# Pads that put the fp32 operands of TensorE in the same phase of 128 bytes as its other operands

## The chip, the cores and the metric
The kernel runs on one core of a Trainium2 chip. The metric is the device time of one execution in microseconds. SBUF has 128 partitions, and every tile below takes the same bytes in each of them; "place" is a tile's first byte within a partition.

## The reference
Two residual layers over x of 1024 tokens by 1024 features, float32.

- Layer 0, a pooling mixer: `h = rms_norm(x)`, `[u, gate] = h @ w_in` (2048 + 2048 features); for four feature groups `diff = window_mean(u) - u` with windows 2, 4, 8, 16; `mixed = (diff @ w_group) * scale`; `x = x + (mixed * silu(gate)) @ w_out`.
- Layer 1, attention: `h = rms_norm(x)`, projections to q, k, v for three groups of 8 heads of 128 and to a gate. q and k are normalised per head and rotated. Each query sees 64 keys on either side at distance 1, 4 or 16 by group; the three outputs are merged with their softmax denominators, multiplied by `silu(gate)` and go through `w_out` onto x.

## The kernel before
The large products keep float32's precision with three matmuls in place of one: each operand is split into a high part of type fp32r and the rest, and `three()` issues high x high (L616), high x low (L617) and low x high (L618) into one sum in PSUM. The moving operand is 512 columns wide, or 256 in the first twelve quarter jobs; the stationary one is always 128 by 128.

- Layer 0 works on transposed x (hTh, hTl: features by tokens) in jobs of order U and G (input products: w stationary, hT moving), M (w stationary, diff moving) and O (zh, zl stationary, w moving).
- Layer 1 goes in 6 chunks (a group of 4 heads), each with K, V and Q parts of 8 token blocks, after the third chunk of each half a G and a Z part. A block of K, V, Q or G is `project()`: 24 matmuls with hT stationary and w moving. A block of Z is `project_out()`: 24 matmuls with yTh, yTl stationary and w moving.
- Between them stand fp32 matmuls without a split: `transpose_x` (L629, from bufU and bufS in turn), `transpose_qk` (L801, qn), `transpose_y` (L789, vv) and `transpose_p` (L820, pp), where ident is the moving operand; `scores` (L811, qT stationary, kT moving); `values` (L833, pt stationary, vv moving). The profile counts each matmul of scores and of values as two.
- Attention of a Q block runs two blocks later, within another block's 24 matmuls: after 12 of them and after 24. The order of TensorE's instructions is written out; there is no scheduler.

Weights come by DMA on SP's queue into raw, ACT makes the high part (`split_hi`) and DVE (`split_lo`) the low part in a ring of slots w0 (4 slots) or w1 (6).

The tiles are laid one behind the other in the order of their declarations (L136 to L200); a tile takes a multiple of 32 bytes, and tiles of an inner `ExitStack` give their room back when it closes, so l0 and l1 begin at the same place, and so do qn and yTh, qT and yTl, kT and xb. Places in bytes, counted from the first tile, `lead` (a pad of 24 floats):

```
hTh   96      rows of 4352 (KD + 1 of them)
hTl   39264
gap   78432   (a pad of 8 floats)
raw   78464
ident 86656
zero, neg_half, edge, pscale, ss, var, rstd  87168 to 87648
l0: diff 87648   w0 120416  zh 153184  zl 161376  bufU 202336  bufS 206496
l1: w1 87648     yTh and qn 155616     yTl and qT 159712
    pp 172992    pt 175040  vv 177088  kT 193472  (rows of 4608)
```

A slot of w is 8192 bytes, its low half 4096 behind the high one. A token block or a head is 512 bytes, and SIDE tokens are 256.

Of the kernel before, what the change touches and what calls it, by code (L numbers as in the profile page):

```python
# [18 lines left out]
F32 = mybir.dt.float32  # L19
# [6 lines left out]
P = 128  # L26
# [11 lines left out]
def encoder_program(nc, x, pool_norm, pool_w_in, pool_w_group, pool_scale, pool_w_out, att_norm, att_w_in,  # L38
# [85 lines left out]
    with ctx:  # L124
        def sb(name, shape, dt, stack=ctx):
            return stack.enter_context(nc.sbuf_tensor(name, shape, dt))
# [15 lines left out]
        hTl = sb("hTl", [P, KD + 1, TPAD], F32R)  # L142
        gap = sb("gap", [P, 8], F32)
        raw = sb("raw", [P, RAW, 1024], F32)
        ident = sb("ident", [P, P], F32)
        zero = sb("zero", [P, 1], F32)
        neg_half = sb("neg_half", [P, 4], F32)
        edge = sb("edge", [P, NG, 2, 8], F32)
# [15 lines left out]
        with ExitStack() as l1:  # L164
            w1 = sb("w1", [P, R1, 2, 1024], F32R, l1)
            ub = sb("ub", [P, 4, HALF * HD], F32, l1)
            mask0 = sb("mask0", [P, 3, 256], F32, l1)
            mask1 = sb("mask1", [P, 2, 256], F32, l1)
            mask2 = sb("mask2", [P, P], F32, l1)
            cosb = sb("cosb", [P, 2, TB, ROPE], F32, l1)  # L170
            sinb = sb("sinb", [P, 2, TB, ROPE], F32, l1)
            wrow = sb("wrow", [P, 2 * NA, ROPE], F32, l1)
            wcol = sb("wcol", [P, 32], F32, l1)[:, 0:2 * NA]
            with ExitStack() as lq:
                qn = sb("qn", [P, 2, HALF * HD], F32, lq)
                qT = sb("qT", [P, 2, HALF, P], F32, lq)
            yTh = sb("yTh", [P, 2, HALF, P], F32R, l1)
            yTl = sb("yTl", [P, 2, HALF, P], F32R, l1)
            with ExitStack() as lc:
                hold = sb("hold", [P, 2, HALF * HD], F32, lc)  # L180
                cosw = sb("cosw", [P, TB, ROPE], F32, lc)
                sinw = sb("sinw", [P, TB, ROPE], F32, lc)
            gate = sb("gate", [P, 3, HALF * HD], F32, l1)
            ropeA = sb("ropeA", [P, HALF, ROPE], F32, l1)
            ropeB = sb("ropeB", [P, HALF, ROPE], F32, l1)
            qss = sb("qss", [P, HALF], F32, l1)
            qvar = sb("qvar", [P, HALF], F32, l1)
            qrstd = sb("qrstd", [P, HALF], F32, l1)
            stat = sb("stat", [P, NA, TB, 2, HALF], F32, l1)
            st0 = sb("st0", [P, TB, 2, HALF], F32, l1)  # L190
            fac = sb("fac", [P, NA, TB, HALF], F32, l1)
            fden = sb("fden", [P, NA, TB, HALF], F32, l1)
            fmin = sb("fmin", [P, TB, HALF], F32, l1)
            pp = sb("pp", [P, 2, 256], F32, l1)
            pt = sb("pt", [P, 2, 256], F32, l1)
            vv = sb("vv", [P, TB, HALF * HD], F32, l1)
            with ExitStack() as lk:
                kT = sb("kT", [P, HALF, KW], F32, lk)
            with ExitStack() as lx:
                xb = sb("xb", [P, 4, D], F32, lx)  # L200
# [1350 lines left out]
```

## Time and profile before

| | us |
|---|---|
| median of 3 runs | 1852.31 (1852.21 to 1852.32) |
| profiled execution | 1851.51 |
| its span, first to last instruction | 1849.5 |
| TensorE busy (matmul) | 1825.0 |
| TensorE busy (weight load) | 1538.9 |
| DVE, ACT, POOL busy | 872.4, 545.5, 153.5 |

PE is TensorE's matmul, PEld its weight load, which overlaps it. Matmuls are pipelined: the next one starts before the one ahead has ended, so a duration is longer than the distance between two starts. Times in rows of a timeline are us from the start of the span.

### The profile page before, as it was taken

What the parts mean: (1) busy time and instruction counts of PE and PEld (TensorE: products, weight loads), DVE (VectorE), ACT (ScalarE), POOL (GpSimd) and SP (SyncE); (2) the same over time, 40 slices, a digit from 0 to 9 for tenths busy, and PEclk for the clock granted to TensorE, in tenths of its full rate; (3) what the DMA queues carried; (4) which work ended last, traced back from release to release, by engine and by line L of the source; (5) the groups of instructions that cost most, each with busy time, mean ns of one, the idle gap of its engine ahead of it and who ended that gap; (6) DMA issues with size and microseconds to landing.
All of it is one profiled execution on the core that took longest, in us unless ns stands there. A gap on an engine that the chain in (4) does not pass through costs nothing.

```text
span 1849.5 us, 22876 instructions
## 1 busy us (share of the span) xinstructions
PE 1825.0 (99%) x8976; PEld 1538.9 (83%) x8976; DVE 872.4 (47%) x1727; ACT 545.5 (29%) x975; POOL 153.5 (8%) x236
## 2 busy tenths in 40 slices
PE   7999999999999999999999999999999999999999
PEld 7888888888888787888889888888878888888877
DVE  5534533633564543454156425523584415532575
ACT  4311211121221423343235424322421223422420
POOL 1000000000000410111012101101100101110100
PEclk9999999999999999999999999999999999999999
DMA  5211111111111421111111111111155111111234
GB/s 172 58 37 55 57 46 46 46 54 39 57 46 57 136 62 60 35 63 53 46 41 53 47 46 46 58 46 46 58 171 171 47 46 41 52 56 35 69 126 148
DMA packets 90506, 121.54 MB, mean 66 GB/s; under 512 B 14369, under 2 KB 52129, under 8 KB 90401
## 3 DMA queue, kind: packets, MB, share of 16 engines
q1 hardware_dynamic: 74304, 85.90, 15.4%
q10 hardware_dynamic: 16096, 34.19, 5.2%
q8 instruction: 72, 1.18, 0.3%
q14 instruction: 34, 0.27, 0.0%
HBM read 99.04 MB, written 21.04 MB: 65 GB/s over the span
## 4 chain that ended last, share of the span: by engine, by line
PE 95%; DVE 3%; ACT 1%; DMA 1%; issue 0%; POOL 0%; ACTq 0%; DVEq 0%; POOLq 0%
PE pair L616 28%; PE pair L618 27%; PE pair L617 27%; PE pair L833 4%; PE pair L811 4%; PE pair L801 2%; PE pair L820 2%; PE pair L629 1%; DVE w L880 0%; DMA xs<-in_x_dram 0%; DVE xs L887 0%; PE pair L789 0%; DVE hTl L894 0%; DVE ub L1119 0%; DVE bufS L902 0%
## 5 line engine op out<-in xcount | busy, mean ns | idle before, releaser
L616 PE MATMUL pair<-w,hTh 128*128 128x512 f32 x1280 | 515.5, 403 | 2.3 <-DVE w L880 1.5
L618 PE MATMUL pair<-w,hTl 128*128 128x512 f32 x1280 | 500.7, 391 | 0.0
L617 PE MATMUL pair<-w,hTh 128*128 128x512 f32 x1280 | 499.4, 390 | 0.0
L618 PEld LDWEIGHTS pair<-w,hTl 128*128 128x128 f32 x1280 | 244.3, 191 | 50.7
L616 PEld LDWEIGHTS pair<-w,hTh 128*128 128x128 f32 x1280 | 244.7, 191 | 46.7 <-DVE w L880 1.9
L617 PEld LDWEIGHTS pair<-w,hTh 128*128 128x128 f32 x1280 | 245.0, 191 | 43.8
L880 DVE TENSOR_TENSOR w<-raw,w 128x1024 fp32r<-128x1024 f32 x140 | 169.2, 1221 | 219.1 <-ACT w L1211 218.2
L616 PE MATMUL pair<-hTh,w 128*128 128x512 f32 (+1 forms) x560 | 209.3, 374 | 2.4 <-DVE hTl L894 2.4
L617 PE MATMUL pair<-hTl,w 128*128 128x512 f32 (+1 forms) x560 | 208.6, 372 | 0.0
L618 PE MATMUL pair<-hTh,w 128*128 128x512 f32 (+1 forms) x560 | 208.6, 372 | 0.0
L1211 ACT ACTIVATE w<-raw 128x1024 fp32r<-128x1024 f32 x144 | 149.9, 1052 | 144.7 <-PE pair L618 141.3
L1368 ACT ACTIVATE pp<-pp,stat 128x256 f32<-128x256 f32 (+1 forms) x192 | 89.3, 466 | 239.8 <-DVE stat L1077 239.8
L1046 DVE TENSOR_REDUCE qss<-qn 128x4 f32<-128x512 f32 x96 | 65.8, 685 | 158.3 <-ACT qn L1333 157.9
L616 PEld LDWEIGHTS pair<-hTh,w 128*128 128x128 f32 x560 | 106.5, 190 | 20.9 <-DVE hTl L894 2.8
L617 PEld LDWEIGHTS pair<-hTl,w 128*128 128x128 f32 x560 | 106.5, 190 | 18.1
L618 PEld LDWEIGHTS pair<-hTh,w 128*128 128x128 f32 x560 | 106.4, 190 | 18.0
L1077 DVE CUSTOM_DVE_ANT_0 pp<-pair,mask 128x256 f32<-128x256 f32 (+1 forms) x192 | 65.8, 377 | 111.2 <-PE pair L820 103.3
L887 DVE TENSOR_TENSOR xs<-pair,xs 128x1024 f32<-128x1024 f32 x64 | 77.4, 1222 | 85.0 <-PE pair L618 84.5
L606 POOL TENSOR_SCALAR qvar<-qss 128x4 f32<-128x4 f32 x96 | 26.1, 272 | 963.6 <-DVE qss L1046 963.6
L616 PE MATMUL pair<-w,zh 128*128 128x512 f32 x256 | 100.1, 391 | 0.5 <-DVE xs L887 0.5
L618 PE MATMUL pair<-w,zl 128*128 128x512 f32 x256 | 99.6, 389 | 0.0
L617 PE MATMUL pair<-w,zh 128*128 128x512 f32 x256 | 99.6, 389 | 0.0
(117 smaller groups left out, 2197.4 us busy)
## 6 DMA issues: line engine op xcount, KB each, us to landing
raw<-in_att_w_in_dram SPq DMA_DIRECT2D x80, 512.0 KB, 3.6
raw<-in_pool_w_in_dram SPq DMA_DIRECT2D x32, 512.0 KB, 4.2
raw<-in_pool_w_out_dram SPq DMA_DIRECT2D x16, 512.0 KB, 3.4
u_spill<-ub ACTq DMA_DIRECT2D x32, 256.0 KB, 2.3
ub<-u_spill SPq DMA_DIRECT2D x32, 256.0 KB, 3.6
xb<-x_spill ACTq DMA_DIRECT2D x16, 512.0 KB, 4.0
xs<-in_x_dram ACTq DMA_DIRECT2D x8, 512.0 KB, 5.4
raw<-in_pool_w_group_dram SPq DMA_DIRECT2D x8, 512.0 KB, 3.5
```

The costliest lines, as they stand in the source:

```text
L616: nc.tensor.matmul(out, lh, rh, start=first, stop=False)
L617: nc.tensor.matmul(out, lh, rl, start=False, stop=False)
L618: return nc.tensor.matmul(out, ll, rh, start=False, stop=last)
L801: last = nc.tensor.transpose(bank(2)[:, P * h:P * h + P], qn[:, n % 2, P * h:P * h + P], ident[:, :])
L811: nc.tensor.matmul(bank(5 + n % 2)[:, 0:key_count(group(c))].rearrange("p (v c) -> p v c", c=P), qT[:, b % 2, h, :], keys(group(c), b, h), ...
L833: last = nc.tensor.matmul(bank(7)[:, P * h:P * h + P], pt[:, n % 2, P * i:P * i + P], vv[:, v, HD * h:HD * h + HD], start=(i == 0), stop=( ...
L880: nc.vector.tensor_tensor(lo_view(u), raw[:, u % RAW, :], hi_view(u).bitcast(F32), ALU.subtract).then_inc(w_lo, 1)
L887: nc.vector.tensor_tensor(xs[:, tb, :], pair[pair_of[("O", g, po, tb)]][:, :], xs[:, tb, :], ALU.add).then_inc(o_added, 1)
L1046: nc.vector.tensor_reduce(qss[:, :], x4, AX_X, ALU.add).then_inc(qss_done, 1)
L1077: nc.vector.tensor_tensor_reduce(pp[:, n % 2, 0:kn], bank(5 + n % 2)[:, 0:kn], mask_of(g, b), -SCALE, 3e38, ALU.add, ALU.min, stat[:, g, b ...
L1211: nc.scalar.activation(hi_view(u), raw[:, u % RAW, :], ACT.Copy).then_inc(w_hi, 1)
L1368: nc.scalar.activation(pp[:, n % 2, 0:kn], pp[:, n % 2, 0:kn], ACT.Exp, bias=stat[:, g, b, 0, h:h + 1], scale=-1.0, accum_out=stat[:, g, b ...
```

## The change
Three tiles that nothing reads or writes are declared: 24 floats ahead of ident, 8 floats behind it, and 8 floats ahead of pp. All else is as before; tiles declared behind a pad are moved by it.

```diff
         raw = sb("raw", [P, RAW, 1024], F32)
+        ident_lead = sb("ident_lead", [P, 24], F32)
         ident = sb("ident", [P, P], F32)
+        ident_gap = sb("ident_gap", [P, 8], F32)
         zero = sb("zero", [P, 1], F32)
...
             fmin = sb("fmin", [P, TB, HALF], F32, l1)
+            rows_lead = sb("rows_lead", [P, 8], F32, l1)
             pp = sb("pp", [P, 2, 256], F32, l1)
             pt = sb("pt", [P, 2, 256], F32, l1)
             vv = sb("vv", [P, TB, HALF * HD], F32, l1)
```

## Rows read from the trace of the kernel before

**Rows 1.** The page, busy time by engine and granted clock in 40 slices.
```profile
PE 1825.0 (99%) x8976; PEld 1538.9 (83%) x8976; DVE 872.4 (47%) x1727; ACT 545.5 (29%) x975; POOL 153.5 (8%) x236
...
PEclk9999999999999999999999999999999999999999
```

**Rows 2.** The page, chain that ended last, by line.
```profile
PE pair L616 28%; PE pair L618 27%; PE pair L617 27%; PE pair L833 4%; PE pair L811 4%; PE pair L801 2%; PE pair L820 2%; PE pair L629 1%; DVE w L880 0%; DMA xs<-in_x_dram 0%; DVE xs L887 0%; PE pair L789 0%; DVE hTl L894 0%; DVE ub L1119 0%; DVE bufS L902 0%
```

**Rows 3.** Waits of TensorE, longest first: total us, times, longest.
```profile
PE pair L629 <- DVE bufU L902: 8.8, 1, 8.8
```

**Rows 4.** Timeline, input jobs of layer 0: start us, duration us, instruction.
```profile
288.62 0.39 PE L617 MATMUL pair<-diff,w 128*128 128x512 f32 x1
...
299.95 0.39 PE L616 MATMUL pair<-hTh,w 128*128 128x512 f32 x1
```

**Rows 5.** Timeline, projections of layer 1, a V part.
```profile
1060.03 0.39 PE L618 MATMUL pair<-w,hTl 128*128 128x512 f32 x1
...
1069.55 0.39 PE L618 MATMUL pair<-w,hTl 128*128 128x512 f32 x1
```

**Rows 6.** Timeline, quarter jobs of layer 0.
```profile
29.75 0.28 PE L618 MATMUL pair<-hTh,w 128*128 128x256 f32 x1
...
31.91 0.28 PE L618 MATMUL pair<-hTh,w 128*128 128x256 f32 x1
```

**Rows 7.** Timeline, output projection of layer 1, one block from transposes to transposes.
```profile
1388.78 0.60 PE L789 MATMUL pair<-ident,vv 128*128 128x128 f32 x4
1389.13 0.47 PE L616 MATMUL pair<-w,yTh 128*128 128x512 f32 x1
1389.44 0.39 PE L617 MATMUL pair<-w,yTh 128*128 128x512 f32 x1
...
1394.57 0.39 PE L618 MATMUL pair<-w,yTl 128*128 128x512 f32 x1
1394.80 0.60 PE L789 MATMUL pair<-ident,vv 128*128 128x128 f32 x4
```

**Rows 8.** Timeline, a G block behind transposes of vv.
```profile
1362.14 0.47 PE L616 MATMUL pair<-w,hTh 128*128 128x512 f32 x1
1362.45 0.39 PE L617 MATMUL pair<-w,hTh 128*128 128x512 f32 x1
...
1367.46 0.39 PE L618 MATMUL pair<-w,hTl 128*128 128x512 f32 x1
```

**Rows 9.** Groups of matmuls by line and operands: busy us, mean ns | idle before.
```profile
L617 PE MATMUL pair<-w,hTh 128*128 128x512 f32 x1280 | 499.4, 390 | 0.0
L617 PE MATMUL pair<-hTl,w 128*128 128x512 f32 x464 | 180.5, 389 | 0.0
L617 PE MATMUL pair<-w,zh 128*128 128x512 f32 x256 | 99.6, 389 | 0.0
L833 PE MATMUL pair<-vv,pt 128*128 128x128 f32 x640 | 87.1, 275 | 0.0
L801 PE MATMUL pair<-ident,qn 128*128 128x128 f32 x384 | 57.6, 272 | 0.0
L820 PE MATMUL pair<-ident,pp 128*128 128x128 f32 x320 | 50.6, 273 | 0.0
L617 PE MATMUL pair<-w,yTh 128*128 128x512 f32 x128 | 50.5, 395 | 0.0
L629 PE MATMUL pair<-ident,bufS 128*128 128x128 f32 x64 | 9.2, 292 | 2.0 <-DVE bufS L902 1.5 <-DVE hTl L894 0.5
L629 PE MATMUL pair<-ident,bufU 128*128 128x128 f32 x64 | 9.2, 292 | 9.1 <-DVE bufU L902 8.8 <-DVE hTl L894 0.3
```

**Rows 10.** Timeline, a K part, from transposes to transposes with 24 matmuls between.
```profile
852.29 0.60 PE L801 MATMUL pair<-ident,qn 128*128 128x128 f32 x4
...
858.22 0.60 PE L801 MATMUL pair<-ident,qn 128*128 128x128 f32 x4
```

**Rows 11.** Timeline, with attention, from transposes to scores with 12 matmuls between.
```profile
757.30 0.60 PE L801 MATMUL pair<-ident,qn 128*128 128x128 f32 x4
...
760.48 1.03 PE L811 MATMUL pair<-kT,qT 128*128 128x256 f32 x4
```

## The prediction, made before the changed kernel ran
> **What bounds the kernel now.** I read the page first. TensorE is busy for 1825.0 of 1849.5 us, and the granted clock is 9 or more tenths in all 40 slices [rows 1]: the reader sees one engine without a hole, at the 2.4 GHz level throughout. The chain of waits says the same: the three matmuls of `three()` (L616 to L618) and the fp32 matmuls hold almost all of it [rows 2], and the longest wait of TensorE for anyone is 8.8 us, once, at the start [rows 3]. So nothing is to be won or lost in a wait. What counts is the distance from one matmul's start to the next, its pitch. I take it from the timeline, by the first and the last start of a stretch and the number of steps between them, and not from the durations, since matmuls overlap (389 ns long, 227 ns apart).
>
> - w stationary, hT or diff moving (input jobs of layer 0): 288.62 to 299.95 in 50 steps, 226.6 ns [rows 4].
> - hT stationary, w moving (projections of layer 1): 1060.03 to 1069.55 in 42 steps, 226.7 ns [rows 5].
> - The same with 256 columns: 29.75 to 31.91 in 18 steps, 120.0 ns [rows 6]. So 256 columns cost 106.7 ns and 13.3 ns are fixed.
> - yT stationary, w moving (output projection of layer 1): 1389.44 to 1394.57 in 22 steps, 233.2 ns [rows 7].
>
> The last one is the odd one: 6.6 ns more, half of the fixed 13.3. It is not the stage. Just before it, hT matmuls follow the same four transposes of vv, and the first step after them takes 0.31 us in both; then 22 steps take 5.01 us with hT [rows 8] and 5.13 us with yT [rows 7]. The grouped rows agree: 389 ns with hT moving and with zh, 395 with yT, on the same w ring and the same 128x512 shape [rows 9]. (hT stationary has 390, since it holds some slower steps behind each batch of transposes.)
>
> **What the tiles' places say.** From the table of places: hTh 96, hTl 39264, diff and w1 87648, w0 120416, zh 153184, yTh 155616. All of them leave 96 when divided by 128. Divided by 256, all leave 96 but yTh (and yTl), which leaves 224. Every step inside these tiles (512 bytes for a block or head, 4352 for a row of hT, 256 for SIDE, 1024 to 8192 in w) is a whole number of 256s, so each pair keeps its relation. The pairs that run at 226.7 ns stand a whole number of 256 bytes apart, and rows of hT that differ by 4352 = 17 x 256 show that nothing above 256 matters. The one pair at 233.2 stands an odd number of 128s apart. I read that as: what counts for a stationary and a moving fp32r operand is their distance in 256 bytes, not in 128.
>
> **The change, part by part.**
> 1. ident goes from phase 0 to 96, pp, pt, vv and kT from 64 to 96; these are all fp32 operands. Transposes already show no dependence on the stationary operand's phase: qn (96) 272 ns, pp (64) 273, bufS (32) and bufU (96) 292 each [rows 9]. With phase 64 on both sides the values' matmuls take 275 ns. If the 2 to 3 ns above a transpose were phase, 640 x 2.5 ns = 1.6 us would go; if instead ident at 0 were what makes a transpose 272, 896 transposes (384 + 320 + 64 + 128) would pay 2.5 ns each, 2.2 us. I take 0, by the four equal transposes, and keep -1.6 and +2.2.
> 2. The two pads around ident are 96 + 32 = 128 bytes. Everything declared after them moves by 128: w0, w1, diff, zh, yT, qn, qT. Their phase in 128 stays. hTh and hTl stand before ident and do not move. So w against zh and diff, and w against yT, keep their distances; **w against hTh and hTl changes from a whole number of 256 bytes to an odd number of 128s**, the relation that yT has today. This edit, which looks like nothing, is the one I charge.
>  - Input jobs: 3 x 464 = 1392 matmuls x 6.6 ns = 9.2 us. The 288 with 256 columns, by the same 6.6, 1.9 us. Together 11.1.
>  - Projections, 3 x 1280 = 3840 matmuls, in three kinds of stretch. Six chunks have 7 gaps each of 24 matmuls between batches of transposes alone: 42 gaps. Such a period takes 5.93 us with hT (852.29 to 858.22) [rows 10] and 6.02 with yT (1388.78 to 1394.80) [rows 7]: 0.09 more, 3.8 us. The 48 steps with attention hold 96 runs of 12; one takes 3.18 us from its transposes on [rows 11]; yT has no such run, so the bounds are 0 and 12 x 6.6 = 0.08 us. I take 0.05, somewhat above half of the 24-run's 0.09, since these runs settle early: 4.8 us. The other 3840 - 1008 - 1152 = 1680 run long: x 6.6 = 11.1 us. Together 19.7.
>  - Sum 30.8 us. Nothing hides it: TensorE has no idle time that could take it up. A slower TensorE only makes DVE's and ACT's work (47 and 29% of the span [rows 1]) easier to hide.
> 3. The small tiles, masks and xb move too; only DVE, ACT and DMA touch them, and these are not on the path [rows 2].
>
> The profiled execution took 1851.51 us, 2.0 above its span, and the median of the runs is 1852.31, so 0.8 more than the profiled one. A difference of pitch carries over whole: 1852.3 + 30.8 = **1883 us**, 1.7% slower. If only the role seen with yT (w moving) counted, it would be +19.7; if only the other, +11.1, 1863. At most all 5520 matmuls pay 6.6 (36.4 us) and the transposes 2.2: 1891. The forecast's own range is 1863 to 1891.
>
> The Trainium skill says otherwise ("TensorE: Matmul & The Clock Gate", section "Step-by-step: what each phase is for"): TensorE reads SBUF through two independent ports, one for the streaming operand and one for the weight load. By that the places of the two operands cannot matter to each other, part 2 costs nothing, and the time stays at 1852. The trace does not bear it out fully: rows 7 and 8 differ by 0.12 us in 22 steps where only the stationary tile differs.
>
> **The rivals.**
> - *Nothing changes.* The relation that counts is the phase in 128 bytes, or none at all, and yT is slow for another reason, such as its two halves lying 4096 bytes apart as those of w do. For it: only one tile is off, so the 256 is read from one case; zh and hT are laid out in longer rows than yT. Against it: the same transposes, the same first step, then a different pitch [rows 7, 8]. Time: 1852.3 with -1.6 to +2.2 from part 1, so 1850.5 to 1854.5. That the change does not quite do what it says belongs here: bufS stays at phase 32, but it is read by 64 transposes only.
> - *Faster.* One mechanism: how a batch of fp32 work ends sets where the next run of fp32r matmuls starts against the weight loads. From transposes to the next fp32 batch, 24 matmuls take 5.93 us [rows 10] and 12 take 3.18 [rows 11]; the 12 between are 2.75, 0.03 over 12 x 226.7, so a long run settles later. If with one phase each run started settled, 0.03 us would go in 42 long runs and, as an estimate, half of that in 96 short ones, 2.7 us, and the values' 1.6 on top: 1848.0. It decides if the place of a fp32 operand sets that start. Against it: the transposes of vv (64) and qn (96) lead to the same settling. It can only win if part 2 costs nothing.
> - *Only one role pays*, 1863 or 1872: a slower case too, within the forecast's range.
>
> **How the numbers follow.** Times that differ by 0.2% (3.7 us) can be told from no change. Forecast (slower, both roles or one) 0.60; nothing 0.28; faster 0.12. The edges of part 1 move a little between neighbours: faster by over 0.2% 0.11, within 0.2% 0.28, slower 0.61. The range takes in nothing and the forecast: 1849 to 1891.
>
> **What would show it.** Right: the pitch of hT with w near 233 in both layers, in the same kind of rows; zh and diff at 226.7 and yT at 233.2 as before; the durations of L616 to L618 with hT near 395; TensorE's count and waits unchanged. Wrong: hT with w still at 226.7. If then the time is the same, the 128-byte reading holds or place does not matter; if yT has moved to 226.7 as well, the place counts by itself and not the distance. Pitches of transposes and values off by over 2 ns would show that part 1 is not nothing.

## The result and the profile after

The changed kernel takes 1876.47 us (median of 4 runs, 1875.87 to 1877.07), the one before 1852.26 us beside it: ratio 1.0132, 95% interval 1.0116 to 1.0148, slower by 24.2 us. The profiled execution took 1876.31 us, its span 1874.4. Three lines were added, so `three()` is at L619 to L621 now.

The first line of the page: the same number of instructions, TensorE's matmuls busy for 25.9 us more, every other engine within 0.5 us of [rows 1].

```profile
PE 1850.9 (99%) x8976; PEld 1538.8 (82%) x8976; DVE 872.9 (47%) x1727; ACT 545.6 (29%) x975; POOL 153.4 (8%) x236
```

The groups of matmuls by operands (busy us, mean ns). Against [rows 9] the hT groups went from 389 or 390 to 395 ns, in either role. zh and yT stayed, and so did the fp32 transposes, whose ident and pp are what the change was about.

```profile
L620 PE MATMUL pair<-w,hTh 128*128 128x512 f32 x1280 | 505.4, 395 | 0.0
L620 PE MATMUL pair<-hTl,w 128*128 128x512 f32 x464 | 183.2, 395 | 0.0
L620 PE MATMUL pair<-w,zh 128*128 128x512 f32 x256 | 99.6, 389 | 0.0
L804 PE MATMUL pair<-ident,qn 128*128 128x128 f32 x384 | 57.5, 272 | 0.0
L823 PE MATMUL pair<-ident,pp 128*128 128x128 f32 x320 | 50.6, 273 | 0.0
L620 PE MATMUL pair<-w,yTh 128*128 128x512 f32 x128 | 50.5, 395 | 0.0
```

The timeline (start us, duration us), in the order of [rows 4 to 8, 10, 11]: input jobs, a V part, quarter jobs, a yT block, the G block behind the transposes of vv, a K part, a run with attention.

```profile
297.05 0.39 PE L621 MATMUL pair<-hTh,w 128*128 128x512 f32 x1
...
304.05 0.39 PE L621 MATMUL pair<-hTh,w 128*128 128x512 f32 x1
...
1074.63 0.39 PE L621 MATMUL pair<-w,hTl 128*128 128x512 f32 x1
...
1084.43 0.39 PE L621 MATMUL pair<-w,hTl 128*128 128x512 f32 x1
...
29.60 0.28 PE L621 MATMUL pair<-hTh,w 128*128 128x256 f32 x1
...
31.73 0.28 PE L621 MATMUL pair<-hTh,w 128*128 128x256 f32 x1
...
1407.81 0.60 PE L792 MATMUL pair<-ident,vv 128*128 128x128 f32 x4
...
1413.83 0.60 PE L792 MATMUL pair<-ident,vv 128*128 128x128 f32 x4
...
1381.92 0.39 PE L620 MATMUL pair<-w,hTh 128*128 128x512 f32 x1
...
1387.05 0.40 PE L621 MATMUL pair<-w,hTl 128*128 128x512 f32 x1
...
864.18 0.60 PE L804 MATMUL pair<-ident,qn 128*128 128x128 f32 x4
...
870.21 0.27 PE L804 MATMUL pair<-ident,qn 128*128 128x128 f32 x1
...
768.31 0.60 PE L804 MATMUL pair<-ident,qn 128*128 128x128 f32 x4
...
771.54 0.38 PE L814 MATMUL pair<-kT,qT 128*128 128x256 f32 x1
```

- Input jobs: 30 steps in 7.00 us, 233.3 ns (226.6 before).
- V part: 42 steps in 9.80 us, 233.3 ns (226.7).
- Quarter jobs: 18 steps in 2.13 us, 118 ns (120.0). These did not get slower.
- A yT block from transposes to transposes: 6.02 us, as before.
- The 22 steps of hT behind vv: 5.13 us (5.01 before), the very figure that yT had.
- A K part's period: 6.03 us (5.93). A run of 12: 3.23 us (3.18).

### The profile page after: what moved, and what is told of

The parts are those of the page before. It is cut to its first block, busy times and chain, and to the rows that moved or that the text cites. A ratio compares the mean times of both kernels' runs of the same rounds, so it can differ in the third digit from the quotient of the medians.

```text
span 1874.4 us, 22876 instructions
## 1 busy us (share of the span) xinstructions
PE 1850.9 (99%) x8976; PEld 1538.8 (82%) x8976; DVE 872.9 (47%) x1727; ACT 545.6 (29%) x975; POOL 153.4 (8%) x236
## 4 chain that ended last, share of the span: by engine, by line
PE 93%; DVE 4%; ACT 1%; issue 1%; DMA 1%; POOL 0%; ACTq 0%; SPq 0%; DVEq 0%; POOLq 0%
PE pair L619 27%; PE pair L621 27%; PE pair L620 27%; PE pair L836 4%; PE pair L814 4%; PE pair L804 2%; PE pair L823 2%; DVE ub L1122 1%; PE pair L632 1%; DVE w L883 0%; ACT w L1214 0%; DVE vv L1125 0%; DVE vv L1124 0%; DVE vv L1123 0%; DMA xs<-in_x_dram 0%
## 5 line engine op out<-in xcount | busy, mean ns | idle before, releaser
L619 PE MATMUL pair<-w,hTh 128*128 128x512 f32 x1280 | 520.1, 406 | 2.2 <-DVE w L883 1.4
L621 PE MATMUL pair<-w,hTl 128*128 128x512 f32 x1280 | 505.8, 395 | 0.0
L620 PE MATMUL pair<-w,hTh 128*128 128x512 f32 x1280 | 505.4, 395 | 0.0
L621 PEld LDWEIGHTS pair<-w,hTl 128*128 128x128 f32 x1280 | 244.5, 191 | 55.7
L619 PEld LDWEIGHTS pair<-w,hTh 128*128 128x128 f32 x1280 | 244.8, 191 | 51.7 <-DVE w L883 1.8
L619 PE MATMUL pair<-hTh,w 128*128 128x512 f32 (+1 forms) x560 | 211.9, 378 | 2.4 <-DVE hTl L897 2.4
L621 PE MATMUL pair<-hTh,w 128*128 128x512 f32 (+1 forms) x560 | 211.2, 377 | 0.0
L619 PEld LDWEIGHTS pair<-hTh,w 128*128 128x128 f32 x560 | 106.2, 190 | 23.6 <-DVE hTl L897 2.8
L621 PEld LDWEIGHTS pair<-hTh,w 128*128 128x128 f32 x560 | 106.2, 190 | 21.1
L619 PE MATMUL pair<-w,zh 128*128 128x512 f32 x256 | 100.1, 391 | 0.5 <-DVE xs L890 0.5
L621 PE MATMUL pair<-w,zl 128*128 128x512 f32 x256 | 99.7, 389 | 0.0
```

The costliest lines, as they stand in the source:

```text
L619: nc.tensor.matmul(out, lh, rh, start=first, stop=False)
L620: nc.tensor.matmul(out, lh, rl, start=False, stop=False)
L621: return nc.tensor.matmul(out, ll, rh, start=False, stop=last)
```

## The experiments

Below, d is the place of the moving operand less that of the stationary one, what is left of it when divided by 256. In the kernel before d is 0 for every pair with w but yT's, where it is 128 (84 matmuls with spread-out columns are an exception, told of further down). The theory going in: d = 128 costs what yT pays. Rivals: the new phase of the fp32 operands is what costs; an operand's place by itself costs, not the distance; only one of the two roles pays. Some expectations name a place in 256 by a count from the first byte of the partition, in which `lead` begins at 128; the table of places counts from `lead`. A 96 in one count is a 224 in the other. Distances are the same in both.

**The fp32 operands' phase alone.** Both pads of the change, but w keeps its distance to hT.

```diff
-        ident_gap = sb("ident_gap", [P, 8], F32)
+        ident_gap = sb("ident_gap", [P, 40], F32)
```

> The pads around ident are 96 + 160 = 256 bytes in place of 96 + 32, so ident, pp, pt, vv and kT have phase 96 as in the change, and w keeps a whole number of 256 bytes to hT. Distance in 256: as the kernel before, 1850.5 to 1854.5 us, hT with w at 226.7 ns. Rival, the fp32 operands' new phase is what costs: as the changed kernel, about 1876, hT with w at 233.

1853.01 us against 1851.17 beside it, ratio 1.0007, interval 0.9998 to 1.0016. The V part's timeline:

```profile
1061.30 0.39 PE L621 MATMUL pair<-w,hTl 128*128 128x512 f32 x1
...
1070.82 0.39 PE L621 MATMUL pair<-w,hTl 128*128 128x512 f32 x1
```

42 steps in 9.52 us, 226.7 ns, as expected. The fp32 phases are not the loss (0.16% at most by the interval), and no gain either.

**The 128 bytes alone.** The kernel before with one pad; no tile changes its phase in 128.

```diff
         ident = sb("ident", [P, P], F32)
+        ident_gap = sb("ident_gap", [P, 32], F32)
```

> The kernel before with one pad of 128 bytes behind ident: no operand changes its phase in 128, all tiles from zero on move by 128 against hT. Distance in 256: 1876 us within 2, hT with w at 233 ns, zh and diff with w at 227, yT with w at 233. Rival, only the fp32 operands' phase matters: 1852. Rival, place by itself: yT would change, since it moves from 96 to 224 in 256 as hT has it: 227 for it.

1874.56 us, one run, against 1851.17 beside it: 23.4 more. The groups, one line lower in the file:

```profile
L618 PE MATMUL pair<-w,hTh 128*128 128x512 f32 x1280 | 505.7, 395 | 0.0
L618 PE MATMUL pair<-hTl,w 128*128 128x512 f32 x464 | 183.3, 395 | 0.0
L618 PE MATMUL pair<-w,zh 128*128 128x512 f32 x256 | 99.8, 390 | 0.0
L618 PE MATMUL pair<-w,yTh 128*128 128x512 f32 x128 | 50.5, 395 | 0.0
```

All but 0.8 us of the loss is there without a single operand of TensorE entering a new phase in 128. The small rest is not explained: hT and w stand at the very places that they have in the changed kernel, yet the 42 steps of the V part take 9.76 us here (232.4 ns) and 9.80 there. yT has moved by 128 with w and is as slow as ever at its new place, so its old place was not the reason.

**Place or distance.** Everything moved by 128, and everything by 32.

```diff
-        lead = sb("lead", [P, 24], F32)
+        lead = sb("lead", [P, 56], F32)
```

> The kernel before with the first pad 128 bytes longer: every tile moves by 128, all distances stay. Distance in 256: 1852 us within 1, every pitch as before. Rival, the place by itself: hT, zh and diff with w would go to 233 ns and the time to 1876 or more, and yT with w to 227.

1853.69 us, one run, 0.7 above the upper end of what was expected. The pitch below is unchanged, and single runs of the kernel before beside it went up to 1853.62. In the other kernel the pad has 32 floats:

> The kernel before with the first pad 32 bytes longer: every tile moves by 32, so hT, w, zh and diff begin at phase 0 in 128 and all distances stay. Distance alone: 1852 us within 1, pitch 226.7 ns. Rival: the fixed 13.3 ns of a matmul (226.7 for 512 columns, 120.0 for 256) is one more piece of 128 bytes that an operand at phase 96 touches; then the pitch goes to about 213 to 216 ns and the time down by about 6768 x 11 ns = 74 us, to some 1778.

1851.04 us. The V part of the first, then of the second:

```profile
1062.20 0.39 PE L618 MATMUL pair<-w,hTl 128*128 128x512 f32 x1
...
1071.72 0.39 PE L618 MATMUL pair<-w,hTl 128*128 128x512 f32 x1
```

```profile
1059.47 0.39 PE L618 MATMUL pair<-w,hTl 128*128 128x512 f32 x1
...
1068.99 0.39 PE L618 MATMUL pair<-w,hTl 128*128 128x512 f32 x1
```

Both 42 steps in 9.52 us, 226.7 ns. So the place itself does nothing; the distance does. The hope that operands at phase 0 lose the fixed 13.3 ns fell: that part is the same at both phases.

**One role.** A pad in layer 0's area alone moves w0, diff and zh, while w1 stays.

```diff
+            l0_lead = sb("l0_lead", [P, 32], F32, l0)
             diff = sb("diff", [P, 2, GB, T], F32R, l0)
```

> The kernel before with a pad of 128 bytes ahead of diff, in layer 0's area alone: w0, diff and zh move together against hT, layer 1 stays. Distance in 256, both roles: input jobs 1392 x 6.6 ns = 9 us more, 1861 us; U and G pitch 233 ns, M and O 227, projections 227. Rival, only a moving w pays: 1852.

1860.04 us against 1851.74, 8.3 more (9 expected):

```profile
L618 PE MATMUL pair<-w,hTh 128*128 128x512 f32 x1280 | 499.3, 390 | 0.0
L618 PE MATMUL pair<-hTl,w 128*128 128x512 f32 x464 | 183.2, 395 | 0.0
L618 PE MATMUL pair<-w,zh 128*128 128x512 f32 x256 | 99.7, 389 | 0.0
```

The jobs in which hT moves pay, the projections (first row) don't. With the V part of the changed kernel, where w moves and pays, both roles count, and their shares separate.

**The other way round: mend yT.**

```diff
-            wcol = sb("wcol", [P, 32], F32, l1)[:, 0:2 * NA]
+            wcol = sb("wcol", [P, 64], F32, l1)[:, 0:2 * NA]
```

> The kernel before with the pad inside wcol 128 bytes longer, so that yT stands a whole number of 256 bytes from w; hT, zh and diff are left alone. Distance in 256: yT with w at about 227 ns in place of 233, 384 matmuls x 6 ns = 2.3 us less, 1849 to 1850 us. Rival, yT is slow for another reason (its halves 4096 bytes apart as those of w): 233 ns and no change.

1850.55 us against 1851.74, ratio 0.9994, interval 0.9985 to 1.0003: half of the 2.3 us that were expected, and too small to tell from none by the time. (The pad also moves the fp32 tiles behind wcol by 128; their transposes keep 272 and 273 ns.) The trace shows the pitch of yT itself:

```profile
1389.99 0.39 PE L617 MATMUL pair<-w,yTh 128*128 128x512 f32 x1
...
1395.00 0.39 PE L618 MATMUL pair<-w,yTl 128*128 128x512 f32 x1
```

22 steps in 5.01 us, what hT took in [rows 8]; with yT 128 off it was 5.13 [rows 7]. The 4096 bytes between yT's halves are still there, so they were not it.

**Other distances.** The pad behind ident with 16, 48, 8 and 24 floats. Since w stands on either side of the subtraction, each kernel gives two distances.

> The kernel before with a pad of 64 bytes behind ident: w stands 64 bytes past a whole number of 256 from hT, so the two differ in phase of 128. If only whole pieces of 128 count, w reaches into one more of them at phase 32 than hT at 96, and the pitch lies between 227 and 240 ns: 1852 to 1885 us. If only the bit of 128 counts, it depends on the bytes: place 96 + 64 = 160 has hT's bit inverted, 1876. Rival, phase in 128 does not matter at all: 1852.

> The same with 192 bytes, 64 short of a whole 256 the other way: if the cost follows the distance to the next whole number of 256, the same time as with 64 bytes; if a shift later and one earlier differ, the order of the two reads counts. Between 1852 and 1885 us.

> w 32 bytes past a whole number of 256 from hT. Theory: the pitch follows the place of the moving operand less that of the stationary one, in 256: 0 gives 226.7 ns, 64 gives 229, 128 gives 233.2, 192 gives 233.4, in both roles. So projections (32) near 228 and U and G (224) between 227 and 233, most likely 230; time 1855 to 1864 us. Rival, a distance just off 0 frees part of the fixed 13.3 ns: a pitch under 226 in one of the roles, and under 1852 us.

> w 96 bytes past a whole number of 256 from hT, at place 64 in 256. Theory: projections (96) between 229 and 233 ns, U and G (160) at about 233.3; 1866 to 1876 us. Rival, cost by the bit of 128 alone, with nothing in between: one of them at 226.7.

The times, one run each, were 1866.34, 1873.16, 1877.25 and 1880.45 us. The last two lie outside what was expected (1855 to 1864 and 1866 to 1876). Input jobs (24 steps) and V part (42 steps) with 64 bytes, then with 192:

```profile
300.93 0.39 PE L619 MATMUL pair<-hTh,w 128*128 128x512 f32 x1
...
306.53 0.39 PE L619 MATMUL pair<-hTh,w 128*128 128x512 f32 x1
...
1071.50 0.39 PE L619 MATMUL pair<-w,hTl 128*128 128x512 f32 x1
...
1081.11 0.39 PE L619 MATMUL pair<-w,hTl 128*128 128x512 f32 x1
```

```profile
299.02 0.39 PE L619 MATMUL pair<-hTh,w 128*128 128x512 f32 x1
...
304.51 0.39 PE L619 MATMUL pair<-hTh,w 128*128 128x512 f32 x1
...
1070.91 0.40 PE L619 MATMUL pair<-w,hTl 128*128 128x512 f32 x1
...
1080.71 0.40 PE L619 MATMUL pair<-w,hTl 128*128 128x512 f32 x1
```

The V part with 32 bytes, then the input jobs with 96:

```profile
1074.99 0.39 PE L619 MATMUL pair<-w,hTl 128*128 128x512 f32 x1
...
1084.80 0.39 PE L619 MATMUL pair<-w,hTl 128*128 128x512 f32 x1
...
301.64 0.39 PE L619 MATMUL pair<-hTh,w 128*128 128x512 f32 x1
...
307.26 0.39 PE L619 MATMUL pair<-hTh,w 128*128 128x512 f32 x1
```

All pitches in ns, from stretches of 24 or 30 steps (hT moving) and 42 steps (w moving). Starts are read to 0.01 us, so differences of 0.4 ns and less mean nothing:

| d | hT moving, w stationary | w moving, hT stationary |
|---|---|---|
| 0 | 226.6 | 226.7 |
| 32 | | 233.6 (9.81 us) |
| 64 | 228.8 (5.49 us) | 228.8 (9.61 us) |
| 96 | | 233.3 (9.80 us) |
| 128 | 233.3 (7.00 us) | 233.3 (9.80 us) |
| 160 | 234.2 (5.62 us) | |
| 192 | 233.3 (5.60 us) | 233.3 (9.80 us) |
| 224 | 233.3 (5.60 us) | |

My picture of a cost that grows with d fell: 32 bytes cost as much as 128. What stands is simpler. Of the distances tried, d = 0 is the one good one, d = 64 costs a third, and any other costs 6.6 to 7.5 ns in these stretches. In the kernel with 64 bytes the jobs with hT moving (d = 192) pay in full and the V part (d = 64) a third; in the kernel with 192 bytes it is the other way round. So it is the difference, with its sign, that counts.

**All operands but ident and bufS at one place in 256**: the pads of the first experiment and the one in wcol together. The expectation forgets ident. By the table of places and the pads it stands at 224 in 256 where hT, w, yT, qn and pp stand at 96, so the transposes have d = 128 here.

```diff
-        ident_gap = sb("ident_gap", [P, 8], F32)
+        ident_gap = sb("ident_gap", [P, 40], F32)
...
-            wcol = sb("wcol", [P, 32], F32, l1)[:, 0:2 * NA]
+            wcol = sb("wcol", [P, 64], F32, l1)[:, 0:2 * NA]
```

> The pads around ident are 256 bytes and the pad within wcol 128 more: all operands of TensorE but bufS are at one place in 256. Theory: yT with w at 227 as in the kernel with that pad alone, the fp32 operands cost nothing and win nothing: 1849.5 to 1852 us. Rival, one phase for all fp32 operands brings the runs behind them to their settled pitch at once: 1846 to 1848.

1851.21 us against 1851.86, ratio 0.9998, interval 0.9989 to 1.0007. It wins nothing that the time can show. No version beat the kernel before clear of its noise; the one with yT mended alone is the lowest.

**One operand of three.** hTl alone moved by 128, with the pad made up for behind it.

```diff
+        low_lead = sb("low_lead", [P, 32], F32)
         with ExitStack() as spare:
             squares = sb("squares", [P, D], F32, spare)
         hTl = sb("hTl", [P, KD + 1, TPAD], F32R)
-        gap = sb("gap", [P, 8], F32)
+        gap = sb("gap", [P, 40], F32)
```

> The kernel before with 128 bytes ahead of hTl and 128 more behind it: hTl alone stands an odd number of 128s from w, hTh and all else as before. If a matmul pays for the distance of its own two operands, one of three pays: L618 in the projections, L617 in U and G; the mean pitch of three near 228.9 ns and 1860 us. If it pays for its moving operand against the weights that are loaded beside it for the next matmul, the step that is longer is that of L617 in the projections. If one odd operand is enough to keep the series from settling, the mean is near 233 and the time near 1876.

1866.95 us (1851.98 beside it, one run each), between the times of the first reading and the last. By line, one more than in the expectation (L617 high x high, L618 high x low, L619 low x high):

```profile
L619 PE MATMUL pair<-w,hTl 128*128 128x512 f32 x1280 | 507.3, 396 | 0.0
L618 PE MATMUL pair<-w,hTh 128*128 128x512 f32 x1280 | 506.2, 395 | 0.0
L617 PE MATMUL pair<-w,hTh 128*128 128x512 f32 x1280 | 516.8, 404 | 2.3 <-DVE w L881 1.5 <-DVE xs L888 0.8
L618 PE MATMUL pair<-hTl,w 128*128 128x512 f32 x464 | 183.2, 395 | 0.0
L617 PE MATMUL pair<-hTh,w 128*128 128x512 f32 x464 | 180.6, 389 | 0.0
L619 PE MATMUL pair<-hTh,w 128*128 128x512 f32 x464 | 180.3, 388 | 0.0
```

With hT moving, only the matmul that streams hTl pays (395 against 389 and 388). With hT stationary two pay (390 and 391 before): L619, whose own weights are hTl, and L618, beside which hTl is loaded for L619. L617 does not (403 before, in a group that holds the slower steps behind transposes). Neither of the single readings gives both. So the loss is paid matmul by matmul and does not spread over the series, but whether it is the running weight load or the loaded weights that disturb the stream stays open.

## Why the prediction was right

- *Part 2, the step that carried the forecast*: right in kind. The 128 bytes that the two pads add up to move w against hT, and the second experiment gives 1874.56 us from them alone. No phase in 128 changes there, so the rival by which only that phase counts (1852) is out. The jobs with hT moving were charged by analogy, since the only slow pair before had w moving; the experiment with one role bears that out.
- *The size*: 30.8 us forecast, 24.9 in the span. Summed over the starts in both traces, the 512-column input jobs took 9.0 us more (forecast 9.2), the projections 16.5 (19.7) and the quarter jobs 0.4 less (1.9 more).
 - The periods with transposes and the attention runs that the rows show came out as forecast: 0.10 us a period (0.09) and 0.05 a run of 12 (0.05). Over all of them it was a little less, 0.07 and 0.04 in the mean.
 - The term that was mis-sized most is the long runs. I had 1680 matmuls in them; sorted by the trace they are 1416, and 114 runs of 12 (4.7 us) and 44 of 24 (3.1 us) hold the rest. Summed over their starts the long ones took 8.7 us more, not 11.1: 6.2 ns each, where the settled V part pays 6.6.
 - The quarter jobs were given 1.9 us by analogy. They got no slower (118 ns for 120.0), some 0.4 us less in sum: a 256-column matmul at d = 128 doesn't pay. That was an analogy across shapes without a row.
 - "Every step inside these tiles is a whole number of 256s" is not true of all. In the K part of the third chunk 84 matmuls take hT's columns 32 bytes apart, from 0 to 28 bytes on. Their weight loads take 0.33 us, and six such steps take 1.48 us both before (1008.89 to 1010.37) and after (1023.26 to 1024.74): 246.7 ns, no loss. The eight blocks of that part grew by 0.2 us together, where eight of the usual kind grow by 0.8.
 - "Nothing hides it" is right but for 1.0 us. TensorE is busy for 25.9 us more and the span is 24.9 longer; the difference came out of the waits of the transposes of vv for DVE, before and after:

```profile
PE pair L789 <- DVE yTl L1137: 5.0, 6, 1.8
PE pair L792 <- DVE yTl L1140: 4.0, 4, 1.7
```

- *Part 1, 0 for the fp32 operands*: right. 272 and 273 ns for the transposes before and after, and the first experiment's interval holds 1.
- *The reading "distance in 256"*: right as used, too narrow as a rule. I had it from one pair at d = 128; 32 bytes cost as much.
- *The rival "nothing changes"* rested on yT being slow for another reason; the mended yT settles that. The "faster" rival needed part 2 to cost nothing; and where part 2 was undone, with the fp32 phases changed, nothing was won.
- On the Trainium skill's two independent ports ("TensorE: Matmul & The Clock Gate", section "Step-by-step: what each phase is for"): the measurement decides against the conclusion I drew from it. Moving hTl alone, with every other distance kept, turns 389 into 395 ns for the matmuls that stream it. The ports may be separate; the two operands' places are not independent in time.

## What to carry to other kernels

When TensorE is the bound, read the pitch by operand pair: a pair with the same shape and a pitch 3% longer than its neighbours is a question about its tiles' places. Here fp32r operands that stream 512 columns against each other want to stand a whole number of 256 bytes apart, in all the slices taken of them. By that, row lengths would have to be multiples of 256 too, which no run here varies. A pad is an edit to every tile declared behind it: compare the distances of all pairs before and after, not the phase of the tile that it was put there for.

## What was not expected of the hardware

- A distance of 32 bytes costs as much as 128 (233.6 and 233.3 ns against 226.7), one of 64 only a third (228.8, in both roles).
- The fixed 13.3 ns of a fp32r matmul (226.7 for 512 columns, 120.0 for 256) is the same with operands at phase 0, 32 bytes on: 226.7 again for 512 columns. What it is stays open, and so does why one distance of 128 gave 233.3 ns in the changed kernel and 232.4 with the 128 bytes alone.
- The fp32 transposes show none of this. They take 272 and 273 ns with ident 160 and 192 bytes past qn and pp in 256 (before), 128 past both (after) and a whole number of 256 from both. The last is the first experiment:

```profile
L804 PE MATMUL pair<-ident,qn 128*128 128x128 f32 x384 | 57.6, 272 | 0.0
L823 PE MATMUL pair<-ident,pp 128*128 128x128 f32 x320 | 50.6, 273 | 0.0
```
